# Two of the four weight sums of each gate/up and down group formed by accumulating transfers in a hybrid decoder trunk

## The chip, the cores and the metric

The kernel runs on one core of one Trainium2 chip. The metric is the device time of one launch in microseconds (us). TensorE (PE) multiplies, ScalarE (ACT) and VectorE (DVE) work on tiles, GpSimd (POOL) and SyncE (SP) mostly issue transfers; all of them run in the order of their own queues and meet at semaphores. The core's 16 DMA engines serve the transfers of all of them.

## What is computed

Two layers on 256 tokens of width 2048, all in float32. Every layer has a mixer, a cross-attention and a SwiGLU feed-forward; the change touches the last one alone:

```python
def swiglu(h, w_gate, w_up, w_down):
    return (jax.nn.silu(h @ w_gate) * (h @ w_up)) @ w_down
...
        h = rmsnorm(x, g[4])
        x = x + rmsnorm(swiglu(h, w_gate[layer], w_up[layer], w_down[layer]), g[5])
```

`w_gate` and `w_up` are 2048x5632, `w_down` is 5632x2048.

## The kernel before

**Precision.** Every weight chunk of 128x2048 values is loaded into one of five slots `wide` (1 MiB each). ACT rounds it to `w_hi` (helper `hi`, L667), DVE forms the rest `w_lo = src - w_hi` (helper `lo`, L1326), and PE adds three products, tokens high with weights high, tokens low with weights high, tokens high with weights low (`product`, L2189). Both `w_hi` and `w_lo` have four slots, so ACT and DVE can be at most four chunks ahead of PE. The semaphores are `hi_done`, `lo_done` and, from PE back, `w_used`.

**Groups.** Most weight strips are multiplied with a seven-product scheme for 2x2 blocks. A group has four blocks of 512x512, which I call by the code's names B11, B12, B22 and B21 (loads n to n+3 of the group), and four more chunks without sums (loads n+4 to n+7 in a gate/up group). In chunk order, the group's chunk c is B11, chunk c+1 is S = B11+B12 (in `w_sum`), c+2 is F2 = B11+B12+B22, c+3 is B21, c+4 is F4 = B12+B22, c+5 is B22, c+6 is F6 = B21+F2, and c+7 to c+10 are the chunks without sums. A chunk of the first seven takes 12 matmuls on PE, one of the last four takes 24. A gate/up stage (`gu0`, `gu1`) has one strip without sums and ten groups; gate and up weights alternate as the two columns of blocks. A down stage (`down0`, `down1`) has two strips, each with two groups, so there are 14 groups per layer and 28 in the program. Within a down strip the second group starts 13 chunks after the first (`B_CHUNK`, `second_group`).

**Who forms the sums.** DVE forms all four with `add` (L1330), in the helper `lead`: S into `w_sum`, then F4 over B12's slot, then F2 over B11's slot; and at the start of `rest11` (of `add_b21` in a down stage) F6 over B21's slot. `add_done` counts the adds, four per group; ACT waits for it before it rounds S, F2, F4 and F6.

**Loads.** SP issues all weight loads in one queue (`load`, L448). Load m waits until the load five before it is used up: the list `slot_free` says what that is, mostly a count of `lo_done`, and for the slot of B11 the count of `add_done` after F6. So the first load behind a group's F6, n+5, can be issued when F6 has been added; n+6, n+7 and n+8 (the next group's B11) follow as DVE does c+4, c+5 and c+6.

**GpSimd.** It computes a few roots and issues the transfers of gains, of keys and values and of the residual `xres`, which is written out and read back around the gate/up stages (`spill_x`, `reload_x`). Between the spill ahead of a gate/up stage and the reload in the down stage its queue holds nothing.

Of the kernel before, what the change touches and what calls it, by code (L numbers as in the profile page):

```python
# [8 lines left out]
ALU = mybir.AluOpType  # L9
# [3 lines left out]
P = 128  # L13
# [14 lines left out]
def build(nc, x, mem, norms, mem_norm, even_w_in, pool_w, pool_scale, even_w_out, odd_w_in, gate_w,  # L28
# [16 lines left out]
    plan = {}  # L45
    at = {"c": 0, "n": 0, "g": 0, "a": 0, "u": 0, "r": 0, "rf": 0}
    slot_free = []
    STRIPS = FF // NB

    SETS = (FT - 8) // 4  # L50
    SECOND = (0, 1)
# [22 lines left out]
    def stage(name, seven=(), rounds=0, sets=None, taken=True, uses=0):  # L74

        pl = plan[name] = dict(at, strips=[])
        for summed in seven:  # L80
            st = Strip(at["c"], at["n"], at["g"] if summed else None, at["a"], at["u"])
            pl["strips"].append(st)
            for k in range(8 if sets is None else DOWN_LOADS):
                if summed and k == B11:
                    slot_free.append((1, 4 * st.g + 4))
                elif sets is not None and k == B_LOAD + B11:
                    slot_free.append((1, 4 * second_group(st).g + 4))
                elif sets is not None and k >= B_LOAD:
                    slot_free.append((0, 2 * (st.c + {B12: B_CHUNK + 4, B22: B_CHUNK + 5, B21: B_CHUNK + 6}.get(
                        k - B_LOAD, k + 6) + 1)))  # L90
                else:
                    chunk = {B12: 4, B22: 5, B21: 6}.get(k, k + 3) if summed else k
                    slot_free.append((0, 2 * (st.c + chunk + 1)))
            at["c"] += (SUMMED if summed else 8) if sets is None else DOWN
            at["n"] += 8 if sets is None else DOWN_LOADS
            at["g"] += (1 if summed else 0) if sets is None else 2
            at["r"] += 0 if sets is None else 1
            at["a"] += 2
            at["u"] += 1
        at["u"] += uses  # L100
        at["r"] += rounds if taken else 1
        at["rf"] += rounds
# [86 lines left out]
    with ExitStack() as ctx:  # L189
# [125 lines left out]

        wide_full = [sem(f"wide_full{i}") for i in range(WIDE)]
        add_done = sem("add_done")
        snap = sem("snap")
        snaps_added = sem("snaps_added")
        prod_done = sem("prod_done")  # L320
# [183 lines left out]
        def _(pool):  # L504
# [41 lines left out]
            def reload_x(kept, used):  # L546
                pool.wait_ge(x_kept, kept_count(kept))
                pool.wait_ge(w_used, used)
                pool.dma_start(xres[:].rearrange("p m n -> p (m n)"), x_dram).then_inc(x_back, 16)

            roots([0, 1], rst_mem)
            load_gain(norms[0, 0])
            roots([0, 1])
# [37 lines left out]
            for l in range(LAYERS):  # L591
                if l == 0:
                    load_pre_gain(norms[0, 2])
                    pool.wait_ge(w_used, sums_used("sb_vu", 1))
                    pool.dma_start(xres[:], x.rearrange("(m p) n -> p m n", p=P)).then_inc(x_again, 16)
                    pool.wait_ge(bank_free[7], plan["pool_map"]["r"] + 2)
                    load_gain(norms[0, 1])
                else:

                    pool.wait_ge(e_used, 3)  # L600
                    pool.dma_start(gnorm_sb[:], gnorm.partition_broadcast(P)).then_inc(gnorm_in, 16)
                    pool.wait_ge(sc_raw, 2 * GH)
# [24 lines left out]
                pool.wait_ge(w_used, sums_used(f"xq{l}", 1))  # L627
                pool.dma_start(vx[:].rearrange("p m n -> p (m n)"), kv_dram[l, 1]).then_inc(kv_in, 16)
                pool.wait_ge(pv_done, 8 * (l + 1))
                load_pre_gain(norms[l, 4])  # L630
                load_gain(norms[l, 3])
                reload_x(f"x_out{l}", sums_used(f"x_out{l}", 1))
                turn_roots()

                spill_x(2 * (3 * l + 2))
                reload_x(f"gu{l}", sums_used(f"down{l}", 1))
                pool.wait_ge(w_used, strip_of(f"down{l}", 1).c + B_CHUNK + 6 + W_SLOTS)
                load_gain(norms[l, 5])
                if l < LAYERS - 1:
                    pool.wait_ge(merged, 4 * (2 * l + 2))  # L640
                    load_pre_gain(norms[l + 1, 0])
                    roots([0, 1])
                    spill_x(6)
                    roots([0, 1], rst)
                    nc.gpsimd.memset(gate_raw[0:96, :], 0.0).then_inc(gate_zero, 1)
                    pool.wait_ge(gate_zero, 1)
                    for row in (0, 32, 64):
                        pool.dma_start(gate_raw[row:row + RANK, :], gate_w).then_inc(gate_in, 16)
                    pool.dma_start(gw_raw[:], odd_w_in[:, 2 * GH * (GK + GV):].rearrange(
                        "(k p) n -> p k n", p=P)).then_inc(gate_in, 16)  # L650
                else:
                    roots([0, 1])
# [3 lines left out]
        def _(act):  # L656
# [33 lines left out]
            def lead(st, before_1=nothing, before_3=nothing, before_2=nothing):  # L690
# [8 lines left out]
                    return  # L699
                hi(st.c, landed(st.n + B11))  # L700
                before_1()
                act.wait_ge(add_done, 4 * st.g + 1)
                hi(st.c + 1, w_sum[:, (st.c + 1) % W_SLOTS, :])
                before_2()
                act.wait_ge(add_done, 4 * st.g + 3)
                hi(st.c + 2, wide[(st.n + B11) % WIDE][:])
                before_3()
                hi(st.c + 3, landed(st.n + B21))
# [35 lines left out]
            def seven(st, q_sb, p5_sb, reuse=(), before_5=nothing, scale=None, b=0, use=None):  # L744
# [3 lines left out]
                act.wait_ge(w_used, c + 1 + W_SLOTS)  # L748
                act.wait_ge(bank_free[b + 1], use)
                nc.scalar.activation(ps[:, b + 1, :], ps[:, b, :], ACT.Copy, scale=-1.0).then_inc(snap, 1)  # L750
                act.wait_ge(add_done, 4 * g + 2)
                hi(c + 4, wide[(st.n + B12) % WIDE][:])

                before_5()
# [7 lines left out]
                act.wait_ge(bank_free[b + 3], use)  # L762
                nc.scalar.activation(ps[:, b + 3, :], ps[:, b + 1, :], ACT.Copy).then_inc(snap, 1)
                nc.scalar.activation(q_sb, ps[:, b + 1, :], ACT.Copy, scale=by_token(scale, 0)).then_inc(snap, 1)
                act.wait_ge(add_done, 4 * g + 4)
                hi(c + 6, wide[(st.n + B21) % WIDE][:])

            def left_banks(st, dsts, func=ACT.Copy, free=(), scale=None):

# [534 lines left out]
        def _(dve):  # L1304
# [32 lines left out]
            def lead(st, before_1=nothing, before_3=nothing, before_2=nothing, second=nothing):  # L1337
# [15 lines left out]
                dve.wait_ge(w_used, c + 2)  # L1353
                add(w_sum[:, (c + 1) % W_SLOTS, :], b11, b12)
                loaded(st.n + B22)
                dve.wait_ge(add_done, 4 * g + 1)
                add(b12, b22, b12)
                dve.wait_ge(add_done, 4 * g + 2)
                add(b11, b12, b11)
                before_2()  # L1360
                lo(c + 1, w_sum[:, (c + 1) % W_SLOTS, :])
                second()
# [13 lines left out]
            def rest11(st, before_5=nothing, before_7=nothing, before_9=nothing):  # L1376
                c, g = st.c, st.g
                b11, b12, b22, b21 = (src_of(st.n + k) for k in range(4))
                dve.wait_ge(add_done, 4 * g + 3)
                add(b21, b11, b21)  # L1380
                lo(c + 4, b12)
                before_5()
                lo(c + 5, b22)
                lo(c + 6, b21)
                before_7()
                for j in range(7, SUMMED):
                    if j == 9:
# [412 lines left out]
            for l in range(LAYERS):  # L1800
# [293 lines left out]
                        dve.wait_ge(bank_free[WORK + m], plan[name]["r"] + i + 2)  # L2094
                        nc.vector.tensor_tensor(ps[:, m, :], ps[:, m, :], left_of(i, m), ALU.add).then_inc(merged, 1)

                def add_b21(st):
                    dve.wait_ge(add_done, 4 * st.g + 3)
                    add(src_of(st.n + B21), src_of(st.n + B11), src_of(st.n + B21))
                    for k, load in ((4, B12), (5, B22), (6, B21)):  # L2100
                        lo(st.c + k, src_of(st.n + load))

                def rest_down(i):
                    st = (d0, d1)[i]
                    second = second_group(st)
                    low = lambda j: lo(st.c + j, src_of(st.n + down_load(j)))
                    add_b21(st)
                    low(7)
                    set_lo(i, 2)
                    snaps_to_banks(st, q_sb[:], p5_sb[:])  # L2110
# [15 lines left out]
                    add_b21(second)  # L2126
                    low(B_CHUNK + 7)
                    set_lo(i, 5)
                    merge_right(second, i)
# [641 lines left out]
```

## Time and profile before

| | us |
|---|---|
| median of 3 runs | 2820.27 |
| lowest and highest run | 2820.04 and 2820.44 |
| span of the profiled execution, first to last instruction | 2819.06 |
| PE busy in it | 2805.5 |
| DVE busy in it | 2385.6 |
| ACT busy in it | 1683.7 |
| POOL busy in it | 57.9 |

The profile is of one execution; its span is 1.2 us shorter than the median, which is what lies around the first and the last instruction. Times of rows count from the span's start. A row of a timeline gives the start, the duration, the engine, the line, the operation, output and inputs, and in brackets how long the engine had been idle and what released it. Matmuls are pipelined, so four of them that last 1.07 us start 0.91 us apart from the next four. The granted TensorE clock was 0.999 of full speed over the span.

### The profile page before, as it was taken

The numbers are of one execution on the slowest core, as the hardware profiler recorded it, in microseconds if no ns is written. First come the engines' busy times: TensorE is split into PE (matmuls) and PEld (weight loads), VectorE is DVE, ScalarE is ACT, GpSimd is POOL, SyncE is SP. The second block draws the span as 40 slices with busy tenths as digits, with TensorE's granted clock in tenths as the row PEclk, the third lists the DMA queues.
The fourth block names the chain that finished last, engine by engine and source line by source line (L and its number), as shares of the span: only waits on it lengthen the run. The fifth ranks groups of instructions, "written<-read, shape, count | busy, mean of one in ns | idle before, by whom it ended". The sixth has DMA issues, their size and how long they took to land. (4 is left out here: it accounts for less than half of the span.)

```text
span 2819.1 us, 31970 instructions
## 1 busy us (share of the span) xinstructions
PE 2805.5 (100%) x12912; PEld 2331.8 (83%) x12912; DVE 2385.6 (85%) x1570; ACT 1683.7 (60%) x1461; POOL 57.9 (2%) x112
## 2 busy tenths in 40 slices
PE   9999999999999999999999999999999999999998
PEld 8888888888888888888888888778888888888887
DVE  7988787799599988989888777899599889889987
ACT  6666555556366656657565765556456566556654
POOL 0000000000000000000000000000000000000000
PEclk9999999999999999999999999999999999999999
DMA  7674755656556456446648554656555565465654
GB/s 269 238 279 166 274 194 191 239 209 240 193 209 224 177 196 239 177 182 231 216 182 293 186 194 168 236 181 234 215 210 196 191 239 197 170 230 198 235 194 149
DMA packets 274690, 595.13 MB, mean 211 GB/s; under 512 B 9024, under 2 KB 9056, under 8 KB 269168
## 3 DMA queue, kind: packets, MB, share of 16 engines
q1 hardware_dynamic: 267968, 532.72, 53.0%
q0 software_dynamic: 5696, 49.88, 4.5%
q10 hardware_dynamic: 880, 10.49, 1.0%
q8 instruction: 103, 1.69, 0.2%
q14 instruction: 43, 0.35, 0.0%
HBM read 572.08 MB, written 20.97 MB: 210 GB/s over the span
## 5 line engine op out<-in xcount | busy, mean ns | idle before, releaser
L1326 DVE TENSOR_TENSOR w_lo<-wide,w_hi 128x2048 fp32r<-128x2048 f32 x574 | 1299.5, 2289 | 259.1 <-ACT w_hi L667 256.5
L667 ACT ACTIVATE w_hi<-wide 128x2048 fp32r<-128x2048 f32 x574 | 1094.0, 1916 | 510.8 <-PE ps L2189 361.8
L2189 PE MATMUL ps<-w_hi,act_hi 128*128 128x512 f32 x3096 | 822.7, 390 | 0.7 <-ACT w_hi L686 0.5
L2189 PE MATMUL ps<-w_lo,act_hi 128*128 128x512 f32 x3092 | 818.2, 389 | 0.5 <-DVE w_lo L1326 0.5
L2189 PE MATMUL ps<-w_hi,act_lo 128*128 128x512 f32 x3092 | 817.6, 389 | 0.0
L2189 PEld LDWEIGHTS ps<-w_lo,act_hi 128*128 128x128 f32 x3092 | 580.1, 188 | 122.3 <-DVE w_lo L1326 1.9
L2189 PEld LDWEIGHTS ps<-w_hi,act_lo 128*128 128x128 f32 x3092 | 580.3, 188 | 120.9
L2189 PEld LDWEIGHTS ps<-w_hi,act_hi 128*128 128x128 f32 x3096 | 578.7, 188 | 120.4 <-issue 2.1
L1330 DVE TENSOR_TENSOR wide<-wide,wide 128x2048 f32<-128x2048 f32 x141 | 323.0, 2291 | 6.5
L667 ACT ACTIVATE w_hi<-w_sum 128x2048 fp32r<-128x2048 f32 x47 | 90.3, 1921 | 116.9 <-DVE w_sum L1330 101.0
L1330 DVE TENSOR_TENSOR w_sum<-wide,wide 128x2048 f32<-128x2048 f32 x47 | 107.6, 2290 | 37.4 <-PE ps L2189 37.4
L1326 DVE TENSOR_TENSOR w_lo<-w_sum,w_hi 128x2048 fp32r<-128x2048 f32 x47 | 107.4, 2285 | 0.0
L2189 PE MATMUL ps<-w_hi,s_hi_kept 128*128 128x512 f32 x368 | 100.9, 396 | 0.0
L2189 PE MATMUL ps<-w_hi,s_lo_kept 128*128 128x512 f32 x368 | 98.5, 389 | 0.0
L2189 PE MATMUL ps<-w_lo,s_hi_kept 128*128 128x512 f32 x368 | 98.5, 389 | 0.0
L2189 PEld LDWEIGHTS ps<-w_hi,s_lo_kept 128*128 128x128 f32 x368 | 69.1, 188 | 14.6
L2189 PEld LDWEIGHTS ps<-w_lo,s_hi_kept 128*128 128x128 f32 x368 | 69.1, 188 | 14.6
L2189 PE MATMUL ps<-w_hi,s_hi_x 128*128 128x512 f32 x288 | 78.1, 393 | 1.2 <-ACT hx L931 0.8
L2189 PEld LDWEIGHTS ps<-w_hi,s_hi_kept 128*128 128x128 f32 x368 | 67.5, 188 | 13.2 <-issue 0.5
L2189 PE MATMUL ps<-w_hi,s_lo_x 128*128 128x512 f32 x288 | 77.0, 389 | 0.0
L2189 PE MATMUL ps<-w_lo,s_hi_x 128*128 128x512 f32 x288 | 77.0, 389 | 0.0
L1236 ACT ACTIVATE act_hi<-mid 128x1024 fp32r<-128x1024 f32 x36 | 38.1, 1057 | 45.1 <-PE ps L2189 45.1
(306 smaller groups left out, 1881.9 us busy)
## 6 DMA issues: line engine op xcount, KB each, us to landing
wide<-in_ffn_w_gate SPq DMA_DIRECT2D x88, 1024.0 KB, 8.1
wide<-in_ffn_w_up SPq DMA_DIRECT2D x88, 1024.0 KB, 7.4
wide<-in_ffn_w_down SPq DMA_DIRECT2D x88, 1024.0 KB, 7.2
wide<-in_odd_w_in SPq DMA_DIRECT2D x48, 1024.0 KB, 5.3
wide<-in_xattn_wv SPq DMA_DIRECT2D x32, 1024.0 KB, 7.0
wide<-in_even_w_in SPq DMA_DIRECT2D x32, 1024.0 KB, 7.3
wide<-in_xattn_wq SPq DMA_DIRECT2D x32, 1024.0 KB, 6.4
wide<-in_xattn_wo SPq DMA_DIRECT2D x32, 1024.0 KB, 6.5
```

What stands on the lines that cost most here:

```text
L667: nc.scalar.activation(w_hi[:, c % W_SLOTS, :], src, ACT.Copy).then_inc(hi_done, 2)
L1236: nc.scalar.activation(act_hi[:, slot:slot + 4, :], mid[:, 8 + 4 * s:12 + 4 * s, :], ACT.Copy)\
L1326: nc.vector.tensor_tensor(w_lo[:, c % W_SLOTS, :], src, w_hi[:, c % W_SLOTS, :].bitcast(F32), ALU.subtract).then_inc(lo_done, 2)
L1330: nc.vector.tensor_tensor(out, a, b, ALU.add).then_inc(add_done, 1)
L2189: return nc.tensor.matmul(dst, lhs, rhs, start=start, stop=stop, skip_group_check=loose)
```

## The change

In the 28 groups of the gate/up and down stages (a list `loaded_sums` keeps their numbers) DVE forms only S and F2, F2 now as B22+S over B11's slot. F4 and F6 are formed by DMAs that GpSimd issues with `accum_op=ALU.add`: B22 is read from HBM again and added to B12's slot, and B21 is read again and added to B11's slot, where F2 stands, once DVE is done with chunk c+2. ACT waits for these on new semaphores `f4_in` and `f6_in`. F6 now lies in B11's slot, so chunk c+6 is read from there, B21's slot is free after chunk c+3, and B11's slot is free after chunk c+6. The other groups of the program keep their four adds.

```diff
@@ stage: when a slot is free
             for k in range(8 if sets is None else DOWN_LOADS):
-                if summed and k == B11:
-                    slot_free.append((1, 4 * st.g + 4))
-                elif sets is not None and k == B_LOAD + B11:
-                    slot_free.append((1, 4 * second_group(st).g + 4))
...
+                by_load = st.g in loaded_sums
+                last_form = {B11: 6, B12: 4, B22: 5, B21: 3 if by_load else 6}
+                if summed and k == B11 and not by_load:
+                    slot_free.append((1, added(st.g, "F6")))
...
-                    chunk = {B12: 4, B22: 5, B21: 6}.get(k, k + 3) if summed else k
+                    chunk = last_form.get(k, k + 3) if summed else k
                     slot_free.append((0, 2 * (st.c + chunk + 1)))
@@ gpsimd
+            def add_block(n, w, row, col):
+
+                return pool.dma_start(wide[n % WIDE][:].rearrange("p (k n) -> p k n", k=4),
+                                      w[row:row + NB, col:col + NB].rearrange("(k p) n -> p k n", p=P),
+                                      accum_op=ALU.add)
+
+            def sums_by_load(st, w0, w1, row, col0, col1):
+
+                pool.wait_ge(add_done, added(st.g, "S"))
+                add_block(st.n + B12, w1, row, col1).then_inc(f4_in, 16)
+                pool.wait_ge(lo_done, 2 * (st.c + 3))
+                add_block(st.n + B11, w0, row, col0).then_inc(f6_in, 16)
...
                 spill_x(2 * (3 * l + 2))
+                for i, st in enumerate(plan[f"gu{l}"]["strips"]):
+                    if st.g is not None:
+                        sums_by_load(st, w_gate[l], w_up[l], NB, i * NB, i * NB)
+                sum_down(l, 0, False)
+                sum_down(l, 0, True)
+                sum_down(l, 1, False)
                 reload_x(f"gu{l}", sums_used(f"down{l}", 1))
+                sum_down(l, 1, True)
@@ scalar, seven
-                act.wait_ge(add_done, 4 * g + 2)
+                if g in loaded_sums:
+                    act.wait_ge(f4_in, landed_sums(g))
+                else:
+                    act.wait_ge(add_done, added(g, "F4"))
                 hi(c + 4, wide[(st.n + B12) % WIDE][:])
...
-                act.wait_ge(add_done, 4 * g + 4)
-                hi(c + 6, wide[(st.n + B21) % WIDE][:])
+                if g in loaded_sums:
+                    act.wait_ge(f6_in, landed_sums(g))
+                    hi(c + 6, wide[(st.n + B11) % WIDE][:])
+                else:
+                    act.wait_ge(add_done, added(g, "F6"))
+                    hi(c + 6, wide[(st.n + B21) % WIDE][:])
@@ vector, lead
-                dve.wait_ge(add_done, 4 * g + 1)
-                add(b12, b22, b12)
-                dve.wait_ge(add_done, 4 * g + 2)
-                add(b11, b12, b11)
+                dve.wait_ge(add_done, added(g, "S"))
+                if g in loaded_sums:
+                    add(b11, b22, w_sum[:, (c + 1) % W_SLOTS, :])
+                else:
+                    add(b12, b22, b12)
+                    dve.wait_ge(add_done, added(g, "F4"))
+                    add(b11, b12, b11)
@@ vector, rest11
-                dve.wait_ge(add_done, 4 * g + 3)
-                add(b21, b11, b21)
+                if g not in loaded_sums:
+                    dve.wait_ge(add_done, added(g, "F2"))
+                    add(b21, b11, b21)
...
-                lo(c + 6, b21)
+                lo(c + 6, b11 if g in loaded_sums else b21)
```

In a down stage the add of F6 in `add_b21` (now `group_end`) is dropped in the same way.

How this stands on DVE, in the second group of the first gate/up stage (`wide_49` is B11, `wide_50` B12, `wide_51` B22, `wide_52` B21, `wide_53` load n+4). Before:

```order
L1330 TENSOR_TENSOR w_sum<-wide_49,wide_50 128x2048 [waits w_used,wide_full1,wide_full0]
L1330 TENSOR_TENSOR wide_50<-wide_51,wide_50 128x2048 [waits add_done,wide_full2]
L1330 TENSOR_TENSOR wide_49<-wide_50,wide_49 128x2048 [waits add_done]
L1326 TENSOR_TENSOR w_lo<-w_sum,w_hi 128x2048 [waits hi_done]
L1326 TENSOR_TENSOR w_lo<-wide_49,w_hi 128x2048 [waits hi_done]
...
L1326 TENSOR_TENSOR w_lo<-wide_52,w_hi 128x2048 [waits hi_done]
L1330 TENSOR_TENSOR wide_52<-wide_49,wide_52 128x2048 [waits add_done]
L1326 TENSOR_TENSOR w_lo<-wide_50,w_hi 128x2048 [waits hi_done]
L1326 TENSOR_TENSOR w_lo<-wide_51,w_hi 128x2048 [waits hi_done]
L1326 TENSOR_TENSOR w_lo<-wide_52,w_hi 128x2048 [waits hi_done]
```

The same group in the changed kernel, on the same engine:

```order
L1379 TENSOR_TENSOR w_sum<-wide_49,wide_50 128x2048 [waits w_used,wide_full1,wide_full0]
L1379 TENSOR_TENSOR wide_49<-wide_51,w_sum 128x2048 [waits add_done,wide_full2]
L1375 TENSOR_TENSOR w_lo<-w_sum,w_hi 128x2048 [waits hi_done]
L1375 TENSOR_TENSOR w_lo<-wide_49,w_hi 128x2048 [waits hi_done]
...
L1375 TENSOR_TENSOR w_lo<-wide_52,w_hi 128x2048 [waits hi_done]
L1375 TENSOR_TENSOR w_lo<-wide_50,w_hi 128x2048 [waits hi_done]
L1375 TENSOR_TENSOR w_lo<-wide_51,w_hi 128x2048 [waits hi_done]
L1375 TENSOR_TENSOR w_lo<-wide_49,w_hi 128x2048 [waits hi_done]
```

Two adds are gone, and the third `w_lo` of the last three reads B11's slot instead of B21's. Over the program DVE has 56 rows fewer; PE's rows are the same ones in the same order.

On SP, the loads that stand behind the first gate/up group: that group's loads n+3 and n+4 are `wide_49` and `wide_50`, and n+5 takes `wide_51`, the slot of its B11. Before:

```order
L448 DMA wide_51<-in_ffn_w_gate 128x4x512 [waits add_done]
L448 DMA wide_52<-in_ffn_w_up 128x4x512 [waits lo_done]
L448 DMA wide_53<-in_ffn_w_up 128x4x512 [waits lo_done]
L448 DMA wide_49<-in_ffn_w_gate 128x4x512 [waits lo_done]
L448 DMA wide_50<-in_ffn_w_up 128x4x512 [waits lo_done]
```

The same five loads in the changed kernel:

```order
L464 DMA wide_51<-in_ffn_w_gate 128x4x512 [waits lo_done]
L464 DMA wide_52<-in_ffn_w_up 128x4x512 [waits lo_done]
L464 DMA wide_53<-in_ffn_w_up 128x4x512 [waits lo_done]
L464 DMA wide_49<-in_ffn_w_gate 128x4x512 [waits lo_done]
L464 DMA wide_50<-in_ffn_w_up 128x4x512 [waits lo_done]
```

The order of the loads is the same; the first of them now waits for chunk c+6 on DVE instead of for the add of F6, and the ones behind it stand in the same queue.

On GpSimd, what stands around a gate/up stage. Before:

```order
L533 TENSOR_TENSOR rst_both<-var,half 128x1 [waits var_done] x2
L544 DMA x_scratch<-xres 128x2048 [waits x_done] x2
L549 DMA xres<-x_scratch 128x4096 [waits w_used,x_kept]
L508 DMA gain<-in_norms 128x2048 [waits w_used]
L511 DMA pre_gain<-in_norms 128x2048 [waits merged]
```

In the changed kernel:

```order
L549 TENSOR_TENSOR rst_both<-var,half 128x1 [waits var_done] x2
L560 DMA x_scratch<-xres 128x2048 [waits x_done] x2
L569 DMA wide_52<-in_ffn_w_up 128x4x512 [waits add_done]
L569 DMA wide_51<-in_ffn_w_gate 128x4x512 [waits lo_done]
L569 DMA wide_50<-in_ffn_w_up 128x4x512 [waits add_done]
L569 DMA wide_49<-in_ffn_w_gate 128x4x512 [waits lo_done]
```

There are 28 such pairs, F4 then F6, 20 of them in the gate/up stages. Three pairs of a down stage stand ahead of the reload of `xres`, one behind it.

## Rows read from the trace of the kernel before

**Rows 1.** The page's busy times by engine, and the span.

```profile
span 2819.1 us, 31970 instructions
PE 2805.5 (100%) x12912; PEld 2331.8 (83%) x12912; DVE 2385.6 (85%) x1570; ACT 1683.7 (60%) x1461; POOL 57.9 (2%) x112
```

**Rows 2.** Busy times by stretch: us, engines, clock, DMA share, GB/s.

```profile
0.00:200.00 200.00, 196.83 (x895) 164.23 (x896) 171.12 (x111) 130.12 (x115) 6.43 (x16) 1.00 0.70 256
1490.00:1900.00 410.00, 408.03 (x2000) 334.60 (x1999) 330.51 (x241) 236.88 (x229) 13.91 (x20) 1.00 0.57 205
2175.00:2800.00 625.00, 625.00 (x2801) 518.46 (x2800) 548.27 (x304) 388.93 (x297) 1.08 (x2) 1.00 0.57 205
2800.00:2819.00 19.00, 10.69 (x48) 8.52 (x46) 7.62 (x12) 1.91 (x6) 1.11 (x2) 0.85 0.28 110
```

**Rows 3.** The chain that ended last, a gate/up period: start, us, what.

```profile
2217.22 40.85 PE ps L2189 x180
2258.07 0.87 PE ps L2691 x8
2258.94 40.82 PE ps L2189 x180
```

**Rows 4.** Timeline of DVE in the gate/up group at 1209 us.

```profile
1208.70 2.29 DVE L1330 TENSOR_TENSOR w_sum<-wide,wide 128x2048 f32<-128x2048 f32 x1 [1.15 <-PE ps L2189]
1211.09 4.62 DVE L1330 TENSOR_TENSOR wide<-wide,wide 128x2048 f32<-128x2048 f32 x2
1224.75 2.29 DVE L1330 TENSOR_TENSOR wide<-wide,wide 128x2048 f32<-128x2048 f32 x1
1226.95 8.90 DVE L1326 TENSOR_TENSOR w_lo<-wide,w_hi 128x2048 fp32r<-128x2048 f32 x4
1250.39 2.29 DVE L1330 TENSOR_TENSOR w_sum<-wide,wide 128x2048 f32<-128x2048 f32 x1 [1.15 <-PE ps L2189]
```

**Rows 5.** Timeline of ACT in the same group: F4, F6, and chunk c+8.

```profile
1222.69 1.91 ACT L667 ACTIVATE w_hi<-wide 128x2048 fp32r<-128x2048 f32 x1
1228.61 3.75 ACT L667 ACTIVATE w_hi<-wide 128x2048 fp32r<-128x2048 f32 x2
1234.46 1.92 ACT L667 ACTIVATE w_hi<-wide 128x2048 fp32r<-128x2048 f32 x1
```

**Rows 6.** Timeline of PE there: c-1, c+4, c+6, c+8, w_lo of c+6.

```profile
1213.84 1.07 PE L2189 MATMUL ps<-w_hi,act_hi 128*128 128x512 f32 x4
1230.95 1.17 PE L2189 MATMUL ps<-w_hi,s_hi_kept 128*128 128x512 f32 x4
1236.49 1.07 PE L2189 MATMUL ps<-w_hi,act_hi 128*128 128x512 f32 x4
1238.31 1.07 PE L2189 MATMUL ps<-w_lo,act_hi 128*128 128x512 f32 x4
1244.65 1.07 PE L2189 MATMUL ps<-w_hi,act_hi 128*128 128x512 f32 x4
```

**Rows 7.** Timeline of SP: the load n+5 of that group.

```profile
1227.07 0.37 SPq L448 DMA_DIRECT2D wide<-in_ffn_w_gate  x1
```

**Rows 8.** SP's load line from 1203 to 1251: issue to landing.

```profile
DMA to landing us min/median/max: 4.9/7.2/9.2
```

**Rows 9.** The windows of that group, columns as in rows 2.

```profile
1215.00:1220.00 5.00, 5.00 (x24) 4.14 (x23) 5.00 (x3) 2.36 (x2) 0.00 (x0) 1.00 0.00 0
1220.00:1227.00 7.00, 7.00 (x33) 5.79 (x32) 7.00 (x8) 5.97 (x5) 0.00 (x0) 1.00 0.01 2
1235.00:1250.00 15.00, 15.00 (x68) 12.43 (x67) 10.02 (x5) 8.62 (x6) 0.00 (x0) 1.00 1.04 383
```

**Rows 10.** GpSimd's transfers, KB each and median us to landing.

```profile
x_scratch<-xres POOLq DMA_DIRECT2D x10, 1024.0 KB, 10.2
gw_raw<-in_odd_w_in POOLq DMA_DIRECT2D x1, 128.0 KB, 6.7
```

**Rows 11.** The window in which GpSimd's reload of `xres` runs beside loads.

```profile
1435.50:1446.00 10.50, 10.50 (x48) 8.69 (x47) 10.22 (x8) 6.40 (x4) 0.35 (x1) 1.00 1.03 408
```

More of the change, by code:

```diff
@@ L47, in build, with added, landed_sums @@
     slot_free = []
+    loaded_sums = []
     STRIPS = FF // NB
+    def added(g, form):
+        before = 4 * g - 2 * sum(1 for k in loaded_sums if k < g)
+        return before + (("S", "F2") if g in loaded_sums else ("S", "F4", "F2", "F6")).index(form) + 1
+    def landed_sums(g):
+        return 16 * (loaded_sums.index(g) + 1)
     SETS = (FT - 8) // 4
@@ L82, in stage @@
             pl["strips"].append(st)
+            if summed and name[:2] in ("gu", "do"):
+                loaded_sums.append(st.g)
+                if sets is not None:
+                    loaded_sums.append(st.g + 1)
             for k in range(8 if sets is None else DOWN_LOADS):
-                if summed and k == B11:
-                    slot_free.append((1, 4 * st.g + 4))
-                elif sets is not None and k == B_LOAD + B11:
-                    slot_free.append((1, 4 * second_group(st).g + 4))
+                by_load = st.g in loaded_sums
+                last_form = {B11: 6, B12: 4, B22: 5, B21: 3 if by_load else 6}
+                if summed and k == B11 and not by_load:
+                    slot_free.append((1, added(st.g, "F6")))
                 elif sets is not None and k >= B_LOAD:
-                    slot_free.append((0, 2 * (st.c + {B12: B_CHUNK + 4, B22: B_CHUNK + 5, B21: B_CHUNK + 6}.get(
-                        k - B_LOAD, k + 6) + 1)))
+                    form = last_form.get(k - B_LOAD)
+                    slot_free.append((0, 2 * (st.c + (k + 6 if form is None else B_CHUNK + form) + 1)))
                 else:
-                    chunk = {B12: 4, B22: 5, B21: 6}.get(k, k + 3) if summed else k
+                    chunk = last_form.get(k, k + 3) if summed else k
                     slot_free.append((0, 2 * (st.c + chunk + 1)))
@@ L317, in build @@
         add_done = sem("add_done")
+        f4_in = sem("f4_in")
+        f6_in = sem("f6_in")
         snap = sem("snap")
@@ L549, in reload_x, with sum_down @@
                 pool.dma_start(xres[:].rearrange("p m n -> p (m n)"), x_dram).then_inc(x_back, 16)
+            def add_block(n, w, row, col):
[7 more added lines that the diff above has]
+                add_block(st.n + B11, w0, row, col0).then_inc(f6_in, 16)
+            def sum_down(l, i, second):
+                st = strip_of(f"down{l}", i)
+                st = second_group(st) if second else st
+                w = w_down[l]
+                sums_by_load(st, w, w, (2 * second + 1) * NB, 2 * i * NB, (2 * i + 1) * NB)
             roots([0, 1], rst_mem)
@@ L701, in lead @@
                 before_1()
-                act.wait_ge(add_done, 4 * st.g + 1)
+                act.wait_ge(add_done, added(st.g, "S"))
                 hi(st.c + 1, w_sum[:, (st.c + 1) % W_SLOTS, :])
                 before_2()
-                act.wait_ge(add_done, 4 * st.g + 3)
+                act.wait_ge(add_done, added(st.g, "F2"))
                 hi(st.c + 2, wide[(st.n + B11) % WIDE][:])
@@ L2095, in merge_left, with group_end @@
                         nc.vector.tensor_tensor(ps[:, m, :], ps[:, m, :], left_of(i, m), ALU.add).then_inc(merged, 1)
[L2097 to L2100, printed above, removed]
+                def group_end(st):
+                    for k, load in ((4, B12), (5, B22), (6, B11)):
                         lo(st.c + k, src_of(st.n + load))
@@ L2106, in rest_down @@
                     low = lambda j: lo(st.c + j, src_of(st.n + down_load(j)))
-                    add_b21(st)
+                    group_end(st)
                     low(7)
@@ L2125, in rest_down @@
                     lead(second, before_2=first_four, before_3=lambda: set_lo(i, 1))
-                    add_b21(second)
+                    group_end(second)
                     low(B_CHUNK + 7)
```

## The prediction, on record before the changed kernel ran

> **What bounds the kernel now.** I read the busy times of the page first. PE is busy 2805.5 us of a span of 2819.1 us [rows 1], so 13.6 us is all that any change of the other engines can give back, unless PE gets less to do; here PE's instructions stay the same. Next I read where those 13.6 us lie, by stretches: 3.2 us in the first 200 us, 2.0 us between 1490 and 1900, and 8.3 us in the last 19 us, where the last norm and the stores run. Between 2175 and 2800, which is the gate/up and down work of the second layer, PE is busy 625.00 of 625.00 us [rows 2]. The reader is to see there that DVE, at 548 of 625 us (88%), looks close to the limit and is still not late once. The chain that ended last says the same: through the gate/up stage it is PE alone, with a period of 40.85 + 0.87 = 41.7 us for a group [rows 3]. So DVE's adds lie beside PE's work, and the kernel is bound by PE.
>
> **What is removed.** 28 groups lose two adds of 2.29 us each (a pair lasts 4.62 us) [rows 4]: 56 x 2.29 = 128 us of DVE. None of it is on the path, since PE never waits in these stages [rows 2]; the gain is 0. Could it reach further? The only stretch with idle PE that isn't the start or the tail has 2.0 us, between 1490 and 1900, and its groups keep their four adds. So the gain is between 0 and 2.0 us, and I take 0: these 2 us are no part of the stages that change.
>
> **What is added on GpSimd.** 56 more transfers. Its queue is in order, but nothing stood in it between the spill and the reload, and the reload of `xres` stands behind a pair whose waits end some chunks before the reload's own wait. An instruction takes it 57.9 / 112 = 0.5 us on average, and POOL is busy 2% [rows 1], so 56 issues are some 29 us on an idle engine. Cost 0.
>
> **What is added as waits.** ACT waits for F4 and F6 to land where it waited for an add. Behind ACT's wait stand its copies between PSUM banks and the next `w_hi`, and then DVE's `w_lo` and SP's loads. I use the group at 1209 us as the model of 20 gate/up groups.
>
> F4's transfer can be issued when S is added, at 1208.70 + 2.3 = 1211.0 [rows 4]. ACT takes F4 at 1222.69 [rows 5], and PE starts with it at 1230.95 [rows 6]: 11.7 us until ACT notices, and 1230.95 - 1.92 = 1229.0, so 18 us until PE does.
>
> F6's transfer needs F2 and DVE's chunk c+2. F2 is now done at 1213.4, one add earlier. `w_hi` of c+2 needs the slot of chunk c-2, which PE leaves at about 1214.2 (it starts c-1 at 1213.84) [rows 6]; with 1.92 us on ACT and 2.29 us on DVE the transfer is issued at about 1218.4. ACT takes F6 at 1228.61 [rows 5]: 10.2 us later. PE starts with it at 1236.49 and wants its `w_lo` at 1238.31 [rows 6], so PE would notice at 1234.5 (ACT) or 1234.1 (both): 15.7 us.
>
> **How long does one accumulating transfer take?** The trace of before has none, so I bound it. Call X the time that 1 MiB of it keeps the 16 DMA engines busy. Below: a plain load. In the window in which the queue is full the loads move 383 GB/s [rows 9], which is 1.0486 MB / 383 GB/s = 2.74 us. Above: the spills of `xres`, also issued by GpSimd and also 1 MiB, land after 10.2 us in the median [rows 10], and if all of that were transfer, X = 10.2. I take 2 x 2.74 = 5.5 us, because each MiB needs a MiB read from HBM and a MiB read from the slot; it is nearer to the load's row since the new transfers have the same 2 KB pieces from the same matrices. Building the pieces is not the limit: one transfer of 2048 pieces of 64 bytes landed in 6.7 us altogether [rows 10], and here there are 512.
>
> The DMA engines are free for it: their share is 0.00 and 0.01 from 1215 to 1227 [rows 9], exactly where F4 and F6 would run. A load that finds the queue empty lands after 4.9 us [rows 8], which is 2.74 + 2.2, so I count 2.2 us of latency. F4 alone lands at 1211.0 + 2.2 + 5.5 = 1218.7, F6 at 1218.4 + 7.7 = 1226.1, both before ACT looks. Cost 0 in the first group.
>
> The Trainium skill (Collectives: The Full Stack, "The bandwidth ceiling: the fold count and why AG ≠ RS ≠ AR") states that a reducing transfer is slower because it has two source reads in the same read ring, not because the addition takes time, and gives a ratio of 1.93 to a copy. By that figure X would be an estimated 5.3 us; no row here shows it, and the forecast would be the same.
>
> **What is moved: the loads.** F6 now lies in B11's slot, so load n+5 waits for `w_lo` of c+6. It was issued at 1227.07, right behind the add of F6 [rows 7]; now it is issued when c+6 is done on DVE, 1228.61 + 1.9 + 2.3 = 1232.8, and three more loads go with it. It is 5.7 us later. It lands 4.9 us on, at 1237.7, and its `w_hi` (chunk c+8) is ready at 1239.6, where before ACT had started it at 1234.46 [rows 5]. PE starts with c+8 at 1244.65 [rows 6]. Five us are left; with the longest landing of this window, 9.2 us [rows 8], 0.7 us would be left. Cost 0, and the thinnest cover of the edit.
>
> **Does it hold from group to group?** Eight loads of a period now start only behind F6, and F6 of the next group only behind them. Around this ring there are 8 x 2.74 = 21.9 us of loads, 2X of sums, 2.2 us until the loads arrive, and 1.9 + 2.3 = 4.2 us for `w_hi` and `w_lo` of c+6: 28.3 + 2X. PE's period is 41.7 us [rows 3], so the ring keeps up while X is below 6.7 us. With X = 5.5 it takes 39.3 us. The sum of the changes is 0: a span of 2819 us, and with the 1.2 us around it the median of before, 2820 us.
>
> **Rivals.**
>
> *The DMA ring becomes the bound (slower).* It decides from X = 6.7 us on. Then each gate/up period lasts 2 (X - 6.7) longer, after a first lead of 1234.5 - 1228.6 = 5.9 us is used up. At X = 8: 9 periods x 2.6 - 5.9 = 17.5 us per layer, 35 us in all, 2855 us. At X = 9.25: 40 us per layer, 2900 us. At X = 10.2, the upper bound: 9 x 7.0 - 5.9 = 57 us per layer, and in a down strip, where 13 chunks (7 x 2.72 + 6 x 5.44 = 51.7 us) stand against 10 loads and a pair (27.4 + 6.4 + 20.4 = 54.2), another 2.5 us for each of four second groups: 124 us, 2944 us. For it speaks that the margin is 1.2 us of X and that the loads already fill the queue from 1235 to 1250 [rows 9]; against it, the idle stretch ahead of them and the estimate of 5.5.
>
> *GpSimd's descriptors are starved by DVE (slower).* If the transfer can't start while DVE runs a two-input operation, each of the two could be late by up to one add, 2.3 us; F6 would land at 1226.1 + 2 x 2.3 = 1230.7 in the first group, past ACT's time and not past PE's, but on the ring it adds up to 4.6 us: 39.3 + 4.6 - 41.7 = 2.2 us per period, 9 x 2.2 - 5.9 = 14 us per layer, 2848 us. Against it: GpSimd's reload of `xres` ran at 408 GB/s together with the loads while DVE was busy 10.22 of 10.50 us [rows 11]. The Trainium skill (SBUF — State Buffer, "SBUF: two separate sides") describes such starvation for DVE operations in a 2-port mode; the trace has two-input operations and agrees that these don't do it.
>
> *The freed DVE time shortens the program (faster).* It needs idle PE time that DVE causes. There are at most 2.0 us of it outside start and tail [rows 2]: 2818 us, which is within 0.2%. For more than that PE itself would have to run faster, and it does 8 matmuls in 1238.31 - 1236.49 = 1.82 us [rows 6] in a stretch in which it never waits; 12 of them make the 2.72 us of a chunk.
>
> **How the numbers follow.** About 0.2% (5.6 us) is what a measurement of this kernel can tell from no change. No change, 2820 us, with its own range of 2817 to 2824: 0.53. The ring by a little, X between 6.9 and 9.25, up to 2900: 0.22. The ring by more: 0.15. Starved descriptors or another late landing, 2826 to 2850: 0.08. Faster by over 0.2%: 0.02. From these, faster 0.02, same 0.53, slower 0.45. The range goes from 2815 to 2900 and leaves out the ring by more and the faster case.
>
> **What would show it.** Right: PE's busy time is the span less 13 to 14 us; DVE's busy time falls by 128 us to about 2258; the DMA share between F4's issue and F6's landing rises from 0 to nearly 1; the new transfers land within 7 to 10 us; ACT waits for a DMA before `w_hi` of c+6 never or for under 2 us; load n+5 is issued some 5.7 us later in the group. Wrong: PE waits for `w_hi` or `w_lo` in every gate/up group, the period is above 41.7 us, and landings of F4 or F6 are above 12 us. If these are long while the DMA share is low, it is not bytes but latency or the issue that X got wrong; then the ring's sum must be made with landings in place of X.

## The result

The changed kernel took 2835.01 us in the median of 4 runs (2834.21 to 2835.81), the kernel before 2820.15 (2819.89 to 2820.44) beside it: a ratio of 1.0053, 95% interval 1.0041 to 1.0065. It is 14.9 us slower. The forecast of no change missed; the time lies inside the range. The profiled execution took 2834.21 us with a span of 2832.0, 12.9 us more than the span of before. The rest of the difference lies outside the spans and in the runs' scatter.

The page of after, which answers to [rows 1]:

```profile
span 2832.0 us, 31970 instructions
PE 2811.0 (99%) x12912; PEld 2332.3 (82%) x12912; DVE 2269.0 (80%) x1514; ACT 1683.9 (59%) x1461; POOL 128.4 (5%) x168
q0 software_dynamic: 35264, 108.60, 16.6%
```

PE is idle for 2832.0 - 2811.0 = 21.0 us instead of 13.6, and busy 5.5 us longer with the same 12912 matmuls. So 7.4 us are waits, and 5.5 us are matmuls that ran slower.

The windows of after, as in [rows 2]:

```profile
200.00:1100.00 900.00, 899.92 (x4151) 751.47 (x4151) 725.57 (x496) 520.33 (x459) 38.72 (x65) 1.00 0.67 224
1100.00:1490.00 390.00, 387.08 (x1718) 320.07 (x1717) 305.59 (x170) 245.25 (x189) 21.18 (x17) 0.99 0.80 243
2175.00:2800.00 625.00, 620.86 (x2771) 513.16 (x2771) 488.21 (x273) 390.73 (x297) 34.69 (x28) 1.00 0.83 251
```

The loss isn't spread over the changed stages. From 200 to 1100 us, of which the first gate/up stage has the last 220 (its first F4 is issued at 877.4), PE has 0.08 us less. The 41.7 us period of [rows 3] is still there:

```profile
2223.75 40.85 PE ps L2240 x180
2264.60 0.87 PE ps L2742 x8
```

What PE waited for over the whole program:

```profile
PE ps L2240 <- DVE q_sb L1460: 5.7, 3, 2.8
PE ps L2240 <- POOL tri L536: 2.2, 1, 2.2
```

The wait for `tri` was there before. The first line is new, and two waits make nearly all of it. Both stand at the same place, one in each layer: chunk c+1 of the first down group, right behind the last gate/up group.

```profile
1307.84 2.07 PE L2240 MATMUL ps<-w_hi,s_hi_x 128*128 128x512 f32 x4 [2.82 <-DVE q_sb L1460]
2592.83 1.20 PE L2240 MATMUL ps<-w_hi,s_hi_x 128*128 128x512 f32 x4 [2.71 <-DVE q_sb L1460]
2623.89 1.20 PE L2240 MATMUL ps<-w_hi,act_hi 128*128 128x512 f32 x4 [1.08 <-ACT act_hi L1285]
```

**How the passage goes wrong.** I compare the last gate/up group of the second layer and the down group behind it. PE, which this passage has not yet delayed, is 6.53 us later on the clock of after than on that of before (its eight small matmuls start at 2556.39 instead of 2549.86). So 6.53 is to be taken off each time of after. SP's rows, before:

```profile
2546.77 0.37 SPq L448 DMA_DIRECT2D wide<-in_ffn_w_gate  x1
```

and after:

```profile
2559.53 0.37 SPq L464 DMA_DIRECT2D wide<-in_ffn_w_gate  x1
```

Load n+5 is issued 2559.53 - 6.53 - 2546.77 = 6.2 us later. DVE's timeline before, from chunk c+8 of the gate/up group on:

```profile
2556.21 2.29 DVE L1326 TENSOR_TENSOR w_lo<-wide,w_hi 128x2048 fp32r<-128x2048 f32 x1 [0.66 <-ACT w_hi L667]
2558.93 4.61 DVE L1326 TENSOR_TENSOR w_lo<-wide,w_hi 128x2048 fp32r<-128x2048 f32 x2 [0.42 <-ACT w_hi L667]
2563.45 0.69 DVE L2062 TENSOR_TENSOR s_sum_x<-mid 128x512 f32<-128x512 f32 x1
...
2566.11 2.29 DVE L2145 TENSOR_TENSOR act_lo<-mid,act_hi 128x2048 fp32r<-128x2048 f32 x1
...
2570.51 2.29 DVE L1330 TENSOR_TENSOR w_sum<-wide,wide 128x2048 f32<-128x2048 f32 x1
2572.90 4.62 DVE L1330 TENSOR_TENSOR wide<-wide,wide 128x2048 f32<-128x2048 f32 x2
2577.44 2.28 DVE L1438 TENSOR_TENSOR s_lo_x<-s_sum_x,s_hi_x 128x2048 fp32r<-128x2048 f32 x1
...
2581.84 0.68 DVE L1407 TENSOR_TENSOR q_sb<-ps,q_sb 128x512 f32<-128x512 f32 x1
```

No row behind that at 2558.93 has a bracket: DVE doesn't wait once up to `q_sb`. Besides the weights it has to form four sums of `mid`, `act_lo` and `s_lo_x` for the down stage: 4 x 0.69 + 2.29 + 2.28 = 7.3 us that no gate/up group has. The add into `q_sb` empties the PSUM bank that PE wants for chunk c+1. It was done at 2582.52, and PE started that chunk at 2583.42: 0.9 us of cover. The same rows after:

```profile
2566.86 2.29 DVE L1375 TENSOR_TENSOR w_lo<-wide,w_hi 128x2048 fp32r<-128x2048 f32 x1 [5.16 <-ACT w_hi L709]
...
2581.55 2.29 DVE L1379 TENSOR_TENSOR w_sum<-wide,wide 128x2048 f32<-128x2048 f32 x1
2583.94 2.29 DVE L1379 TENSOR_TENSOR wide<-wide,w_sum 128x2048 f32<-128x2048 f32 x1
2587.68 2.29 DVE L1491 TENSOR_TENSOR s_lo_x<-s_sum_x,s_hi_x 128x2048 fp32r<-128x2048 f32 x1 [1.44 <-ACT s_hi_x L833]
...
2592.09 0.68 DVE L1460 TENSOR_TENSOR q_sb<-ps,q_sb 128x512 f32<-128x512 f32 x1
```

and ACT's row for the `w_hi` of c+8, after:

```profile
2564.84 1.92 ACT L709 ACTIVATE w_hi<-wide 128x2048 fp32r<-128x2048 f32 x1 [4.03 <-DMA wide<-in_ffn_w_gate]
```

The late load makes ACT wait 4.03 us. `w_lo` of c+8 is 2566.86 - 6.53 - 2556.21 = 4.1 us late, S is 4.5 us late, and `q_sb` 3.7 us. Less 0.9 of cover that is a wait of 2.8 us for PE, and the row of PE shows 2.71. The F4 add of 2.3 us that is gone from the down group, right behind S, brought back only 0.8 us of the 4.5: behind it DVE now waits 1.44 us for ACT's `s_hi_x`.

In the prediction's model group the same lateness had room. SP's last load of this row, n+5, is issued at its end, and DVE's rows follow:

```profile
1203.31 29.45 SPq L464 DMA_DIRECT2D wide<-in_ffn_w_gate  x3
```

```profile
1239.64 2.29 DVE L1375 TENSOR_TENSOR w_lo<-wide,w_hi 128x2048 fp32r<-128x2048 f32 x1 [5.08 <-ACT w_hi L709]
...
1247.78 2.29 DVE L1375 TENSOR_TENSOR w_lo<-wide,w_hi 128x2048 fp32r<-128x2048 f32 x1 [0.42 <-ACT w_hi L709]
1249.99 2.29 DVE L1379 TENSOR_TENSOR w_sum<-wide,wide 128x2048 f32<-128x2048 f32 x1
```

Here after runs 0.56 us ahead of before (ACT takes F6 at 1228.05 instead of 1228.61). S is added at 1249.99 + 0.56 = 1250.55, and before it was 1250.39 [rows 4]: 0.2 us late. In before DVE had waited 3.15 us ahead of the next group's first chunk, and 1.15 us ahead of S [rows 4], and that took the lateness in:

```profile
1246.95 2.29 DVE L1326 TENSOR_TENSOR w_lo<-wide,w_hi 128x2048 fp32r<-128x2048 f32 x1 [3.15 <-ACT w_hi L667]
```

### The profile page after: what moved, and what is told of

It reads as the page before. It is cut to its first block and busy times, and to the rows that moved or that the text cites. A ratio compares the mean times of both kernels' runs of the same rounds, so it can differ in the third digit from the quotient of the medians.

```text
span 2832.0 us, 31970 instructions
## 1 busy us (share of the span) xinstructions
PE 2811.0 (99%) x12912; PEld 2332.3 (82%) x12912; DVE 2269.0 (80%) x1514; ACT 1683.9 (59%) x1461; POOL 128.4 (5%) x168
## 3 DMA queue, kind: packets, MB, share of 16 engines
q1 hardware_dynamic: 267968, 532.72, 52.5%
## 5 line engine op out<-in xcount | busy, mean ns | idle before, releaser
L1379 DVE TENSOR_TENSOR wide<-wide,wide 128x2048 f32<-128x2048 f32 x57 | 130.5, 2290 | 2.6
L1379 DVE TENSOR_TENSOR w_sum<-wide,wide 128x2048 f32<-128x2048 f32 x47 | 107.5, 2287 | 12.9 <-PE ps L2240 12.9
L2240 PEld LDWEIGHTS ps<-w_hi,s_hi_x 128*128 128x128 f32 x288 | 54.3, 192 | 19.2 <-DVE q_sb L1460 6.4
```

The lines of the kernel that those rows point to most:

```text
L1379: nc.vector.tensor_tensor(out, a, b, ALU.add).then_inc(add_done, 1)
L2240: return nc.tensor.matmul(dst, lhs, rhs, start=start, stop=stop, skip_group_check=loose)
```

## The experiments

Two theories. **A, the passage:** what costs time is the slot. F6 stays in B11's slot, so load n+5 and those behind it are issued some 6 us late, which matters only where DVE has no idle time behind it, at the passage from the last gate/up group to the first down group. **B, the bytes:** what costs time is the transfers, by what they add to the DMA queues or by landing late. All kernels compute the whole reference. Each group of runs had the kernel before beside it: medians of 2819.92 us (e1 to e4), 2819.98 (e5 to e8) and 2819.77 (e9 and e10).

**e4: the change in the last gate/up group of each layer alone,** 2 groups of 28.

```diff
-            if summed and name[:2] in ("gu", "do"):
+            if summed and name[:2] == "gu" and len(pl["strips"]) == len(seven):
                 loaded_sums.append(st.g)
```

> The change in the last gate/up group of each layer alone, 2 of 28 groups. Theory A: nearly the whole loss, 2830 to 2834 us. Theory B: two lone groups find the DMA engines free, 2820 to 2823 us.

Measured: 2831.64 us, ratio 1.004 (1.0026 to 1.0055). Two groups bring 11.7 of the 14.9 us. PE's waits:

```profile
PE ps L2240 <- DVE q_sb L1458: 6.8, 2, 3.4
```

Both waits are 3.4 us long where after has 2.8 and 2.7, since the down group keeps its F4 add here. The profiled execution was the slowest of the five (2835.3 us); it has one more wait, of 2.0 us for `w_hi` at 1905 us, in a stage that the edit doesn't touch.

**e1: the complement,** 26 groups, all but these two.

```diff
-            if summed and name[:2] in ("gu", "do"):
+            if summed and (name[:2] == "do" or (name[:2] == "gu" and len(pl["strips"]) < len(seven))):
```

> The change in all groups but the last gate/up group of each layer, which keeps its four adds on DVE and its old slots. Theory A (the loads behind a group come 5 us later because the last form lies in B11's slot, and only the passage from gate/up to down, where DVE has extra work, has no cover for that): the stalls of 3 us at the start of the down stages and the half clock behind them are gone, 2820 to 2822 us. Theory B (the doubled reads fill the DMA engines, and the loads of the whole gate/up stage fall behind by its end): the backlog of nine groups is still there, the stall stays in part, 2826 to 2834 us.

Measured: 2826.91 us, 1.0026 (1.0017 to 1.0035). The long waits for `q_sb` at the passage are gone (0.4 us in all are left), but 7.0 us remain where A gave at most 2, and the time lies in the range that B gave. PE's timeline shows a second place in each layer, in the first down group:

```profile
1334.49 1.21 PE L2240 MATMUL ps<-w_hi,act_hi 128*128 128x512 f32 x4 [1.14 <-ACT act_hi L1285]
...
2616.68 1.20 PE L2240 MATMUL ps<-w_hi,act_hi 128*128 128x512 f32 x4 [1.37 <-ACT act_hi L1285]
```

So A as first put was too narrow; whether the rest comes from this place or from the bytes, the next runs decide. The losses of e4 and e1 add up to 18.7 us, more than the 14.9 of the change: the waits of e4 are longer, and e1 waits for `act_hi` in both layers, where after does so in the second alone.

**e2: F4 alone by transfer, in the 28 groups.** DVE adds F6 over B21's slot as before, and the slots are free when they were before.

```diff
-                pool.wait_ge(lo_done, 2 * (st.c + 3))
-                add_block(st.n + B11, w0, row, col0).then_inc(f6_in, 16)
...
-                if g not in loaded_sums:
-                    dve.wait_ge(add_done, added(g, "F2"))
-                    add(b21, b11, b21)
+                dve.wait_ge(add_done, added(g, "F2"))
+                add(b21, b11, b21)
```

> F4 by an accumulating transfer in all 28 groups, F6 by DVE into B21's slot as before, so the loads are issued as before. Theory A: 2819 to 2821 us, PE never waits in the down stages. Theory B: half of the extra bytes, half of the loss, 2824 to 2830 us.

Measured: 2819.98 us, 1.0000 (0.9990 to 1.0009). Its window of the second gate/up and down stages:

```profile
2175.00:2800.00 625.00, 625.00 (x2799) 518.52 (x2798) 519.84 (x291) 387.30 (x297) 17.87 (x15) 1.00 0.70 226
```

The DMA share is 0.70 where before had 0.57, DVE has 28 us less, and PE lost nothing and won nothing. 28 transfers cost 0, where B gave 2824 us or more: it fails for this half.

**e3: the slot alone.** No transfer; DVE forms all four sums, F6 over B11's slot.

```diff
-                last_form = {B11: 6, B12: 4, B22: 5, B21: 3 if by_load else 6}
+                last_form = {B11: 6, B12: 4, B22: 5, B21: 4 if by_load else 6}
...
+                dve.wait_ge(add_done, added(g, "F2"))
+                six = b11 if g in loaded_sums else b21
+                add(six, b11, b21)
```

> No accumulating transfers: DVE does all four adds, but F6 is written into B11's slot and the slots are freed as in the changed kernel (B21's one after chunk c+4). Theory A: the loads are late by as much or more, since DVE is also 4.6 us busier per group, so 2832 to 2842 us, with the stall at the start of both down stages. Theory B: no extra bytes, 2820 to 2821 us.

Measured: 2868.44 us, 1.0171 (1.0155 to 1.0186). Without one byte more of traffic it loses three times what the change loses.

```profile
PE ps L2228 <- DVE q_sb L1446: 27.7, 18, 5.0
```

The sign is A's, the size isn't (at most 2842 us were expected): I had counted the passage alone. With four adds and late loads DVE is late in nearly every gate/up group, 0.6 to 1.5 us each (0.62 at 1101.51, 0.69 at 1187.74), and 5.0 us at the passage. So in the changed kernel it is of use after all that DVE has two adds less: that pays for the slot in the other groups.

**e5: the first nine gate/up groups of each layer,** 18 groups, and **e7: 24 groups,** all but the last gate/up group and the first down group of each layer. A function picks the groups; e5 and, in the second diff, e7:

```diff
+    def by_transfer(name, i, second, strips):
+
+        return name[:2] == "gu" and i < strips - 1
```

```diff
+    def by_transfer(name, i, second, strips):
+
+        return i < strips - 1 if name[:2] == "gu" else (i or second)
```

> The change in the first nine gate/up groups of each layer alone (18 of 28 groups), no down group. The theory that stands: a group can give its loads 5 us later where PE's and DVE's work of the next groups covers it, and only the passage to down and the first down group can't. 2820 to 2822 us. If the doubled reads matter in themselves, 2823 us or more, since 36 of the 56 transfers are still there.

> The change in 24 of 28 groups: without the last gate/up group and the first down group of each layer. With the last gate/up group alone taken out, 7 us were left, and PE waited 1.3 to 1.5 us for the rounded tokens that stand behind a late load in ACT's queue in the first down group. If that group is the second place, 2820 to 2822 us. If it is the down stage as a whole, or the bytes, 2824 us or more.

Measured: e5 2821.94 us, 1.0006 (0.9997 to 1.0016); e7 2822.83, 1.0010 (1.0001 to 1.0020). With both places left out the new waits of over 0.5 us are gone from e7:

```profile
PE ps L2253 <- POOL tri L544: 2.2, 1, 2.2
PE ps L2253 <- ACT w_hi L737: 1.5, 3, 0.5
```

e5 lies in the range that was expected. e7 lies between its two ranges (to 2822, and from 2824), so it decides less. Going from e1 to e7 takes 4.1 us away and with them both waits for `act_hi`: e1's second place is the first down group, as far as these 4.1 us go. What e7 still has over before, 2.9 us in the median, I can't place. Its profiled execution was its fastest (2821.47 us, span 2819.4), only 0.3 us longer in span than before's, so the trace doesn't show the rest.

**e8: F6 alone by transfer,** into B11's slot, with F4 added by DVE.

```diff
-                pool.wait_ge(add_done, added(st.g, "S"))
-                add_block(st.n + B12, w1, row, col1).then_inc(f4_in, 16)
+                pool.wait_ge(add_done, added(st.g, "F2"))
                 pool.wait_ge(lo_done, 2 * (st.c + 3))
                 add_block(st.n + B11, w0, row, col0).then_inc(f6_in, 16)
```

> F6 alone by an accumulating transfer into B11's slot, in all 28 groups; F4 stays on DVE. The late-loads theory: the loads are as late as in the changed kernel and DVE has one add more per group ahead of F2, so at least its loss, 2835 to 2850 us. A theory of bytes: half of them, 2824 to 2830 us.

Measured: 2880.66 us, 1.0215 (1.0200 to 1.0231).

```profile
PE ps L2231 <- DVE q_sb L1451: 31.4, 18, 5.0
PE ps L2231 <- DVE act_lo L2115: 5.7, 6, 1.8
```

Half the transfers of the change, and a loss four times as large, far above the 2850 us expected. From the changed kernel it differs by who forms F4: DVE with an add of 2.3 us a group, which F6's transfer also waits behind, instead of a transfer. That costs 46 us: once the loads are late DVE can't afford it. It is also 12 us slower than e3, which has one add more on DVE and frees B11's slot after the same chunk (B21's one chunk later). There F6 is an add and here a transfer. In a gate/up group of e8 DVE is done with chunk c+2 at 1233.59, and ACT takes F6 9.5 us later, after an idle time:

```profile
1243.06 3.72 ACT L706 ACTIVATE w_hi<-wide 128x2048 fp32r<-128x2048 f32 x2 [1.91 <-issue]
```

In the same group of e3 it takes F6 7.4 us after c+2 (1229.79 to 1237.19), without idle time. So where DVE is late the transfer lands later than an add would be done. The profile names no releaser for the 1.91 us and no run takes the landing away by itself, so that this makes the 12 us is likely and not shown.

**e9: the slot alone, in the last gate/up group of each layer.** This is before, with `F6` written over B11's slot in two groups by the same DVE add. On SP two loads per group wait for something else: n+5 for chunk c+6 instead of for the add of F6, and n+8, behind it in the queue, for c+4 instead of c+6. No instruction is added and no byte more is moved.

```diff
+            if summed and name[:2] == "gu" and len(pl["strips"]) == len(seven):
+                loaded_sums.append(st.g)
...
+                by_load = st.g in loaded_sums
+                last_form = {B11: 6, B12: 4, B22: 5, B21: 4 if by_load else 6}
+                if summed and k == B11 and not by_load:
+                    slot_free.append((1, added(st.g, "F6")))
...
-                add(b21, b11, b21)
+                six = b11 if g in loaded_sums else b21
+                add(six, b11, b21)
...
-                lo(c + 6, b21)
+                lo(c + 6, six)
```

> The kernel before with one difference: in the last gate/up group of each layer DVE writes F6 into B11's slot, so SP's load n+5 waits for w_lo of c+6 instead of for the add. No accumulating transfer, no byte more. Before, that load was issued at the add's end; now two or three of DVE's operations later, 6.6 us. Late-loads theory: a stall of 3 to 4 us at the start of each down stage with the half clock behind it, 2830 to 2835 us. If the transfers were needed for the loss: 2820 to 2822 us.

Measured: 2832.21 us (2831.16 to 2832.83), 1.0044 (1.0030 to 1.0057): 12.4 us slower. B had before's time for it. Its rows at the passage of the second layer; PE is 4.97 us later on this clock than on before's (2554.83 against 2549.86 for the eight small matmuls).

```profile
2558.35 0.37 SPq L465 DMA_DIRECT2D wide<-in_ffn_w_gate  x1
```

```profile
2565.78 2.29 DVE L1366 TENSOR_TENSOR w_lo<-wide,w_hi 128x2048 fp32r<-128x2048 f32 x1 [5.25 <-ACT w_hi L703]
2580.47 2.28 DVE L1370 TENSOR_TENSOR w_sum<-wide,wide 128x2048 f32<-128x2048 f32 x1
2591.80 0.68 DVE L1448 TENSOR_TENSOR q_sb<-ps,q_sb 128x512 f32<-128x512 f32 x1
```

```profile
2592.54 1.57 PE L2230 MATMUL ps<-w_hi,s_hi_x 128*128 128x512 f32 x4 [3.98 <-DVE q_sb L1448]
```

The load is 6.6 us late, `w_lo` 4.6, S 5.0, `q_sb` 5.0, and PE waits 3.98 us: the same steps as after, without the 0.8 us that the down group's missing add gives back. With e4 (2831.64) it says that in these two groups the transfers themselves cost nothing that can be told from their absence.

**e6: before, with F4 by transfer in one group of the second layer's mixer output,** where PE had waited for 0.8 us (part of the 2.0 us of [rows 2]). It tests the faster rival where the profile gave it most room. **e10: e2 and e6 together,** 29 transfers.

```diff
-            if summed and name[:2] in ("gu", "do"):
+            if summed and name == "mix_out1":
...
+                    sums_by_load(strip_of("mix_out1", 1), odd_w_out, odd_w_out, NB, 2 * NB, 3 * NB)
```

> The kernel before, with F4 alone by an accumulating transfer, in one group: that of the second layer's mixer output, around 1861 us, where PE waits for DVE three times, 2 us in all. DVE's add of F4 (2.29 us) is on the way to these waits, loads are issued as before. 2818 to 2819 us; 2820 us if ACT's rounding takes the place of the add.

> F4 by an accumulating transfer in all 28 groups and in the group of the second layer's mixer output, F6 by DVE, loads as before. With F4 in that one group alone the median was 0.8 us below the kernel before. The sum of both: 2819.0 to 2819.4 us, at most 1 us faster; in the other groups the DVE time that is freed brings nothing.

Measured: e6 2819.16 us, 0.9997 (0.9987 to 1.0006); e10 2819.19 us, 0.9998 (0.9989 to 1.0007). The wait of 0.8 us, which in before was one for ACT's `hx` at 1871.59, is gone, and a later one of the same stretch grew by 0.3 us. All ten runs of e6 lie below all 25 of before beside them, by 0.8 us in the median, but both intervals hold 1. If it is a gain, it is under 1 us; no version that I ran is faster than before by more than its interval allows.

## Why the prediction was wrong

**What was wrong.** The step that failed is "the group at 1209 us as the model of 20 gate/up groups", and with it "Cost 0, and the thinnest cover of the edit". The model held for 18 of the 20 (e5, with these alone, is 2.0 us above before, and its interval holds 1). The other two are followed by a down stage, and there DVE has 7.3 us of other work ahead of what PE wants next and no idle time in which to take a late load in. The profile of before had it: DVE's timeline at 2558 to 2582 without one bracket. I had weighed the cover of `w_hi` and `w_lo` for PE in the gate/up group (5 us) and not that of DVE's next products, which was 0.9 us. The moved loads cost 2 x 2.8 us of waits here. The first down group, where PE waits 1.08 + 0.15 us in the second layer, is the same step: "the sum of the changes is 0" never looked at it.

A second term was missing. After the two long waits PE's matmuls ran slower for a while. The windows around the first wait (clock is the third column from the right):

```profile
1305.00:1308.00 3.00, 0.18 (x2) 0.16 (x1) 3.00 (x3) 2.10 (x3) 0.00 (x0) 0.87 0.71 130
1308.00:1314.30 6.30, 6.30 (x16) 4.90 (x17) 6.30 (x6) 2.48 (x3) 1.29 (x1) 0.52 0.20 27
1314.30:1320.00 5.70, 5.70 (x31) 4.82 (x30) 4.21 (x2) 3.12 (x4) 0.00 (x0) 1.00 0.86 157
```

From 1308.0 to 1314.3 the granted clock was 0.52, so PE ran at the level of 1.2 GHz: 16 matmuls in 6.3 us, and 31 in the next 5.7 us at 1.00. Behind the wait of the second layer the clock fell for a shorter time:

```profile
2593.00:2599.00 6.00, 6.00 (x20) 4.77 (x21) 6.00 (x5) 3.11 (x3) 1.28 (x1) 0.72 0.15 16
```

That is how a wait of 2.8 us costs more than 2.8 us. At 2.72 us for the 12 matmuls of a chunk, as in a stretch without waits, 16 matmuls last 3.6 us. So the first place cost an estimated 2.7 us more; in the second 16 matmuls took 5.35 us (2592.83 to 2598.18), 1.7 more. Together that is 4.4 of the 5.5 us by which PE's busy time grew.

**None of the three rivals came.** *The DMA ring:* the price of a transfer can now be read. In queue q0 56 transfers add 0.166 x 2832 - 0.045 x 2819 = 343 us, which is X = 6.1 us (4.5% is q0's share before). I had taken 5.5, with the ring to decide at 6.7. The period stayed 41.7 us, so the ring kept up, with 0.6 us of X to spare. *Starved descriptors:* GpSimd's issues and their landings:

```profile
L569 POOL DMA_DIRECT2D wide<-in_ffn_w_up x20: 1273/1288/1358, 877.4 to 2539.1; - x20
DMA to landing us min/median/max: 8.3/8.7/10.3
```

I had 7 to 10 us for a landing. One issue keeps POOL 1.29 us, not 0.5, so 56 take 72 us; POOL is idle otherwise. ACT waited for these transfers 3 times in 56, 4.4 us in all. The Trainium skill (SBUF — State Buffer, "SBUF: two separate sides") has DVE starve such transfers in a 2-port mode. Here F4's transfer, issued at 1211.20, moved 181 GB/s while DVE was busy 4.48 of 5.00 us (the window from 1215 below), and F6's, issued at 1218.25, ran while it was busy 5.66 of 7.00 us, so for these two-input operations the trace agrees with the prediction's reading. *DVE's freed time:* the adds fell by 128.3 us (the wide adds 323.0 us in 141 before, 130.5 in 57 and 64.2 in 28 after), as predicted, and brought nothing, in e2 and e10 too. DVE's busy time fell by 116.6, less than the adds, since rows that stand back to back overlap by up to 0.1 us and rows behind a wait don't.

**What was right.** The windows that were empty in [rows 9] were filled as forecast:

```profile
1215.00:1220.00 5.00, 5.00 (x24) 4.14 (x23) 4.48 (x5) 1.48 (x2) 1.29 (x1) 1.00 0.98 181
1220.00:1227.00 7.00, 7.00 (x33) 5.79 (x32) 5.66 (x5) 5.72 (x5) 0.00 (x0) 1.00 0.90 150
```

In the model group load n+5 was issued at 1203.31 + 29.45 - 0.37 = 1232.4, against 1232.8 forecast, and ACT took c+8 at 1237.62 against 1237.7 (with the 0.56 us between the clocks, 0.2 and 0.5 us later than forecast). The mechanism by which time was lost, later loads behind a slot that is held longer, was in the prediction; its place and its price weren't, and it had no rival of its own.

The Trainium skill (Collectives: The Full Stack, "The bandwidth ceiling: the fold count and why AG ≠ RS ≠ AR") gives 1.93 as the measured ratio of AllGather, which copies, to ReduceScatter, whose add needs two source reads. Reckoned as X was above, SP's plain loads take 0.525 x 2832 us for 532.72 MB, 2.93 us for 1 MiB. So the ratio of this trace is 6.1 / 2.93 = 2.1, near the page's and a little above; the X of 6.1 us decides, not the 5.5 that the prediction took.

## What to carry to other kernels

A repeated group is a model only for its own kind: look at the last one ahead of each new stage by itself, on the engine that the edit makes late, and count that engine's idle time up to the next thing that the bound engine wants. Where its timeline has no bracket, lateness goes through in full. An edit that takes work from an engine and holds a buffer longer is two edits; e9 shows what the second cost by itself in two groups, 12.4 us, and e2 that the first alone was worth nothing. They are not independent either: e3 and e8 show that the second costs 49 and 61 us where DVE keeps adds that the change takes away.

## What the runs showed of the hardware

- An accumulating transfer of 1 MiB from HBM kept the 16 DMA engines busy for 6.1 us, a plain load for 2.9, and moved 150 to 181 GB/s at a DMA share of 0.90 to 0.98, where loads moved 383 at a full one [rows 9]. GpSimd's instruction for it lasted 1.29 us.
- A wait of PE of 2.8 us was followed by a granted clock of 0.52 for 6.3 us, one of 2.7 us by 0.72 over 6.0 us. Behind the wait of 1.08 us at 2623.89 the clock stayed at 1.00:

```profile
2624.00:2627.00 3.00, 2.85 (x12) 2.04 (x13) 2.35 (x2) 3.00 (x2) 0.00 (x0) 1.00 1.06 388
```
